# A two-layer hybrid decoder: the split products of two token tiles alternate in the dense pieces

## The chip, the core and the metric

The kernel runs on one NeuronCore of one Trainium2 chip. The metric is the device time of one execution in microseconds, the median over runs.

## The reference, cut to what matters

The program is a two-layer causal decoder over 512 tokens of width 1024, all in float32. Layer 0 mixes with a gated DeltaNet (4 heads) and an HGRN2 (4 heads) behind one input projection; layer 1 mixes with a multi-scale retention. Each mixer has an output projection and a residual, and behind each mixer stands a hierarchical mixture of experts (16 experts, two per token).

```python
h = rms_norm(x, norm_mix_w[layer])
mix = even_mixer(h, ...) if layer % 2 == 0 else retention_mixer(h, ...)
    # even: split_cols(h @ w_in, EVEN_SPLITS), conv + silu on q, k, v, recurrences, ... @ w_out
    # retention: split_cols(h @ w_in, ODD_SPLITS), rotary on q, k, recurrence, ... @ w_out
x = x + mix
h = rms_norm(x, norm_ffn_w[layer])
x = x + hierarchical_moe(h, ...)
```

What the change touches are the dense projections `h @ w_in` and `... @ w_out`.

## The kernel before, in words

**Split products.** Every dense operand is held as two rounded halves, a high and a low one (`wh`, `wl` of the weights, `HTH`, `HTL` of the transposed activations). One product of two float32 tiles is made of three TensorE products, high by high, high by low and low by high, all added into the same PSUM bank. The helper `mm3` (lines 661 to 665) issues them; its three lines are L663, L664 and L665 of the profile. In L663 and L664 the stationary operand is the same one, but each product has a weight load of its own.

**Blocks and pieces.** The projections are cut into 26 blocks of 512 columns (`BLOCKS`, numbers `db` = 0 to 25): 0 to 7 are the even input projection (q, k, v, hf, hi, hq, z, hg), 8 and 9 its output projection, 10 to 21 the odd input projection (rv0, rq0, rk0, rv1, rg0, rg1, then rq1, rk1, rv2, rv3, rg2, rg3), 22 to 25 the odd output projection. A block is done in four pieces `kp`; a piece holds 256 of the 1024 rows of the contraction (`k2` = 0, 1). A block fills the four PSUM banks `ps[:, t, :]`, t = 0 to 3. In q, k, v, hf, hq, rq and rk a bank holds 128 features by 512 tokens (`feature`: the weight is stationary), in the others 128 tokens by 512 columns (the activation is stationary). A piece has 4 tiles x 2 x 3 = 24 products, a block 96.

**Who reads the banks.** Blocks 0 to 7 and the rg blocks are read out of PSUM by ScalarE (semaphore `dense_read["act"]`), the others by VectorE (`dense_read["dve"]`). TensorE tells of a finished tile with `dense_ready`, one increment after the last product of the tile in piece 3. The reader takes the tiles in the order 0 to 3 and increments `dense_read` when it is done with a tile. All blocks use the same four banks, so the first product of block `db` into bank `t` waits until tile `t` of block `db - 1` has been read (L2142).

How long a tile's reading takes differs. In q, k, v ScalarE makes two copies (L1153, and L1154, which releases the bank) and VectorE convolves with L1683 and L1684; the copy of tile t waits for the convolution of tile t - 2, and the silu and, in q and k, the square of tile t - 2 (L1159 to L1165) stand ahead of it on ScalarE. In rq and rk VectorE multiplies each bank by sine and cosine (L1706, and L1707, which releases it). In rv ScalarE copies and VectorE subtracts (L1726 releases). In rg ScalarE reads with a silu (L1208) into two buffers, which VectorE frees (L1733, L1734); VectorE starts when GpSimd has made the head's root (L838), which stands on GpSimd behind a piece's split (L827).

**The order of the work.** `schedule()` is a list written out by hand, and every engine goes through it in order. In it a block is four `("piece", db, kp)` steps with other steps between; where the recurrences need TensorE, pieces are cut into `part`s of two tiles, always (0, 1) or (2, 3). Between blocks 0 and 1 stand the 24 narrow products `ba`, between 1 and 2 `ba_tok`; between 14 and 15, and 20 and 21, stands a retention output `ro`. Blocks 8 and 10, and pieces 2 and 3 of blocks 9 and 25, are not done by `piece` but by `rows` and `outnorm`, which finish one tile at a time; the experts have loops of their own (`gate_up`, 24 products into one bank). These keep using `mm3`.

**Weights.** SyncE loads a piece (512 KB) into a raw buffer, ScalarE rounds it into `wh`, and VectorE or GpSimd subtracts for `wl`. There are four split buffers (`NSPL`); one is free again when TensorE has used the piece (`piece_used`, `dense_ready`).

Of the kernel before, what the change touches and what calls it, by code (L numbers as in the profile page):

```python
# [71 lines left out]
def first_piece(db):  # L72

    return 4 * db + (6 * NE if db >= MOE_AT[0] else 0)
# [71 lines left out]
def evac_engine(db):  # L146
    kind, which, _ = BLOCKS[db]
    return "dve" if kind.endswith("out") or isinstance(which, tuple) and which[0] != "rg" else "act"


def evac_count(db, t):

    return 4 * sum(evac_engine(b) == evac_engine(db) for b in range(db)) + t + 1
# [167 lines left out]
def build(nc, a, out):  # L321
    ctx = ExitStack()
    with ctx:
        def sb(name, shape, dt=F32):
            return ctx.enter_context(nc.sbuf_tensor(name, shape, dt))

        def sem(name):
            return ctx.enter_context(nc.semaphore(name))
# [7 lines left out]
        wh = sb("wh", [P, NSPL, 2, 512], F32R)  # L336
        wl = sb("wl", [P, NSPL, 2, 512], F32R)
        X = sb("x", [P, NT, DM])
        HTH = sb("hT_hi", [P, KD, SEQ], F32R)
        HTL = sb("hT_lo", [P, KD, SEQ], F32R)  # L340
# [18 lines left out]
        ps = ctx.enter_context(nc.psum_tensor("ps", [P, 8, 512], F32))  # L359

        def reg(off, n):
            return ar[:, off:off + n]
# [149 lines left out]
        piece_used, dense_ready = sem("piece_used"), sem("dense_ready")  # L512
        dense_read = {"act": sem("dense_read_act"), "dve": sem("dense_read_dve")}
# [63 lines left out]
        def wait_lo(eng, i):  # L577

            eng.wait_ge(lo_dve if lo_by_dve(i) else lo_pool, lo_count(i))
# [30 lines left out]
        def transposed_of(db):  # L610

            return (HTH2, HTL2) if db in (22, 23) else (HTH, HTL)
# [45 lines left out]
        def cols(T, w=P):  # L658
            return slice(T * w, T * w + w)

        def mm3(dst, lh, ll, rh, rl, first, last):

            nc.tensor.matmul(dst, lh, rh, start=first, stop=False)  # L663
            nc.tensor.matmul(dst, lh, rl, start=False, stop=False)  # L664
            return nc.tensor.matmul(dst, ll, rh, start=False, stop=last)  # L665
# [42 lines left out]
        first = reg(RO + 1576, NE)  # L708
# [1274 lines left out]
        def _(pe):  # L1983
            mm = nc.tensor.matmul
# [122 lines left out]
            def hT_ready(db, t=NT - 1):  # L2107

                last = {0: ("hT", 0), 8: ("yT", 0, 0), 10: ("hT", 2), 22: ("yT", 1, 0), 24: ("yT", 1, 1)}.get(db)
                if last:  # L2110
                    tile_is_read(pe, last + (t, 1))
# [19 lines left out]
            def piece(db, kp, part=tuple(range(NT))):  # L2131
                i = first_piece(db) + kp
                sl = i % NSPL
                kind, which, _c = BLOCKS[db]
                if kp == 0 and part[0] == 0:
                    hT_ready(db)
                pe.wait_ge(hi_done, i + 1)
                wait_lo(pe, i)
                feature = which in ("q", "k", "v", "hf", "hq") or (kind == "odd_in" and which[0] in ("rq", "rk"))
                for t in part:  # L2140
                    if kp == 0 and db > 0:
                        pe.wait_ge(dense_read[evac_engine(db - 1)], evac_count(db - 1, t))  # L2142
                    H, L = transposed_of(db)
                    for k2 in range(2):
                        k = 2 * kp + k2
                        first, last = kp == 0 and k2 == 0, kp == 3 and k2 == 1
                        if feature:

                            ins = mm3(ps[:, t, :], wh[:, sl, k2, cols(t)], wl[:, sl, k2, cols(t)], HTH[:, k, :], HTL[:, k, :], first, last)
                        else:  # L2150
                            ins = mm3(ps[:, t, :], H[:, k, cols(t)], L[:, k, cols(t)], wh[:, sl, k2, :], wl[:, sl, k2, :], first, last)
                    if kp == 3:
                        ins.then_inc(dense_ready, 1)
                if kp < 3 and part[-1] == NT - 1:
                    ins.then_inc(piece_used, 1)

# [376 lines left out]
            for hf in range(2):  # L2533
                ins = mm(ps[:, hf, :], one_row, wrow[:, 512 * hf:512 * hf + 512], start=True, stop=True)
            ins.then_inc(s_("wb0_spread"), 1)
            for step in SCHEDULE:
                k = step[0]
# [14 lines left out]
                elif k == "rows":  # L2552
                    if step[1] != MOE_AT[0]:
                        rows(*step[1:])
                elif k == "piece":
                    piece(step[1], step[2])
                elif k == "part":
                    piece(*step[1:])
                elif k == "tok":
                    tok(step[1], step[2])  # L2560
# [95 lines left out]
```

## Time and profile before

| | |
|---|---|
| Time of the kernel, median of 3 runs | 1202.81 us (1201.9 to 1204.03) |
| Profiled execution, first to last instruction (span) | 1207.7 us |
| TensorE products busy | 1119.9 us (93%), 7019 of them |
| TensorE weight loads busy | 919.5 us (76%), beside the products |
| VectorE busy | 687.4 us (57%) |
| ScalarE busy | 596.7 us (49%) |
| GpSimd busy | 416.2 us (34%) |
| TensorE's granted clock, mean | 0.962 |

The page of the profile lists busy time by engine, the chain of work that ended last, and groups of instructions by line. A timeline has one row for each instruction: its start and its length in microseconds, engine, line, operation, what it writes and reads, and in brackets the idle time before it with what ended it. PE is TensorE, PEld its weight loads, ACT ScalarE, DVE VectorE, POOL GpSimd. A product's length in the records is longer than the distance to the next one's start, since products overlap; the distance between starts is what counts. The profiled execution's span is 4.9 us longer than the median of the timed runs; no other time of that execution is given.

### The profile page before, as it was taken

Reading aid. Unit: us, or ns where it says so; the run is one execution under the profiler, and the core shown is the slowest. Engines: PE = TensorE matmul, PEld = TensorE weight load, DVE = VectorE, ACT = ScalarE, POOL = GpSimd, SP = SyncE. Lnnn points to the kernel's source line nnn. Section 1 sums busy time; section 2 is a strip of 40 time slices with the busy share of each in tenths; the row PEclk is TensorE's granted clock in tenths of the full one; section 3 lists DMA queues with packets and bytes.
Section 4 is the critical chain, followed back from the end, with each engine's and each line's share of the span. In section 5 each row is a group of like instructions: output and inputs, shape, how many; then the busy total and the mean of one; then the engine's idle time right before and its main releaser. Section 6 shows DMA issues by size and latency. Waiting matters only on the chain.

```text
span 1207.7 us, 19553 instructions
## 1 busy us (share of the span) xinstructions
PE 1119.9 (93%) x7019; PEld 919.5 (76%) x7019; DVE 687.4 (57%) x977; ACT 596.7 (49%) x873; POOL 416.2 (34%) x348
## 2 busy tenths in 40 slices
PE   6998999999999699998899999999999996999980
PEld 4786887778788588886778888888888885788870
DVE  3434434358743899995617442453432136999975
ACT  4555234251433489996332433233342233899971
POOL 4343311210123144445253335442334331344442
PEclk8998999999999799999899999999999997999995
DMA  9232311112216599995642222322222363999955
GB/s 253 59 86 55 70 38 37 53 36 72 71 26 228 182 342 378 375 366 210 235 131 88 79 79 78 115 88 73 85 70 88 100 193 115 359 374 377 366 205 217
DMA packets 89283, 194.73 MB, mean 161 GB/s; under 512 B 20157, under 2 KB 21241, under 8 KB 88186
## 3 DMA queue, kind: packets, MB, share of 16 engines
q1 hardware_dynamic: 67562, 159.87, 39.6%
q10 hardware_dynamic: 11856, 17.07, 4.1%
q0 software_dynamic: 9792, 16.80, 3.7%
q8 instruction: 48, 0.79, 0.3%
q14 instruction: 25, 0.20, 0.1%
HBM read 189.50 MB, written 23.07 MB: 176 GB/s over the span
## 4 chain that ended last, share of the span: by engine, by line
PE 86%; DVE 6%; ACT 3%; DMA 2%; issue 2%; POOL 1%; POOLq 0%; SPq 0%; DVEq 0%; ACTq 0%
PE ps L663 25%; PE ps L665 24%; PE ps L664 24%; PE ps L2412 2%; PE ps L2204 2%; PE ps L2057 1%; DMA arena<-y 1%; PE ps L2089 1%; PE ps L2340 1%; DMA arena<-hs,slot_rows 1%; DVE arena L1433 1%; DMA x<-in_x_dram 1%; PE ps L2033 1%; PE ps L2020 1%; PE ps L2482 1%
## 5 line engine op out<-in xcount | busy, mean ns | idle before, releaser
L827 POOL TENSOR_TENSOR wl<-raw,wh 128x1024 fp32r<-128x1024 f32 x98 | 238.5, 2441 | 408.4 <-ACT wh L991 408.1
L663 PE MATMUL ps<-wh,hT_hi 128*128 128x512 f32 x864 | 348.2, 403 | 3.9 <-DVE hT_lo L1886 2.4
L665 PE MATMUL ps<-wh,hT_lo 128*128 128x512 f32 x864 | 339.4, 393 | 0.0
L664 PE MATMUL ps<-wl,hT_hi 128*128 128x512 f32 x864 | 338.9, 392 | 0.0
L991 ACT ACTIVATE wh<-raw 128x1024 fp32r<-128x1024 f32 x116 | 122.7, 1068 | 220.2 <-PE ps L665 201.5
L663 PEld LDWEIGHTS ps<-wh,hT_hi 128*128 128x128 f32 x864 | 163.6, 189 | 39.4 <-issue 4.6
L665 PEld LDWEIGHTS ps<-wh,hT_lo 128*128 128x128 f32 x864 | 163.2, 189 | 34.6
L664 PEld LDWEIGHTS ps<-wl,hT_hi 128*128 128x128 f32 x864 | 163.7, 189 | 30.8
L663 PE MATMUL ps<-hT_hi,wh 128*128 128x512 f32 x288 | 117.6, 408 | 8.8 <-ACT arena L1154 6.0
L1861 DVE TENSOR_TENSOR wl<-arena,wh 128x1024 fp32r<-128x1024 f32 x96 | 114.3, 1223 | 5.0 <-ACT wh L1250 2.8
L1861 DVE TENSOR_TENSOR wl<-raw,wh 128x1024 fp32r<-128x1024 f32 x92 | 109.5, 1224 | 11.4 <-ACT wh L991 4.8
L664 PE MATMUL ps<-hT_lo,wh 128*128 128x512 f32 x288 | 115.0, 399 | 0.0
L665 PE MATMUL ps<-hT_hi,wl 128*128 128x512 f32 x288 | 114.7, 398 | 0.0
L1250 ACT ACTIVATE wh<-arena 128x1024 fp32r<-128x1024 f32 x94 | 98.7, 1070 | 8.8 <-PE ps L665 6.8
L1250 ACT ACTIVATE wh<-raw 128x1024 fp32r<-128x1024 f32 x84 | 88.1, 1072 | 7.1 <-PE ps L665 3.3
L663 PEld LDWEIGHTS ps<-hT_hi,wh 128*128 128x128 f32 x288 | 55.6, 193 | 23.4 <-issue 4.9
L665 PEld LDWEIGHTS ps<-hT_hi,wl 128*128 128x128 f32 x288 | 55.7, 193 | 12.0
L664 PEld LDWEIGHTS ps<-hT_lo,wh 128*128 128x128 f32 x288 | 55.7, 193 | 11.0
L872 POOL COPY cur_rows<-slot_rows 128x1 uint32 (+1 forms) x32 | 8.6, 269 | 136.8 <-PE ps L2412 136.8
L838 POOL TENSOR_TENSOR small<-small 128x4 f32<-128x4 f32 (+1 forms) x10 | 14.5, 1448 | 99.8 <-DVE small L1605 99.8
L1005 ACT ACTIVATE arena<-x 128x1024 f32<-128x1024 f32 x20 | 21.2, 1058 | 48.4 <-DVE x L1415 33.3
L1301 ACT ACTIVATE hT_hi<-ps 128x512 fp32r<-128x512 f32 x64 | 34.7, 595 | 20.2 <-PE ps L2412 18.8
(323 smaller groups left out, 1575.3 us busy)
## 6 DMA issues: line engine op xcount, KB each, us to landing
raw<-in_moe_w_gate_up_dram SPq DMA_DIRECT2D x64, 512.0 KB, 10.7
arena<-in_moe_w_gate_up_dram SPq DMA_DIRECT2D x64, 512.0 KB, 10.3
raw<-in_odd_w_in_dram SPq DMA_DIRECT2D x48, 512.0 KB, 3.7
raw<-in_even_w_in_dram SPq DMA_DIRECT2D x32, 512.0 KB, 4.7
arena<-in_moe_w_down_dram SPq DMA_DIRECT2D x32, 512.0 KB, 11.7
raw<-in_moe_w_down_dram SPq DMA_DIRECT2D x32, 512.0 KB, 14.0
arena<-y ACTq DMA_DIRECT2D x8, 1024.0 KB, 8.4
raw<-in_odd_w_out_dram SPq DMA_DIRECT2D x16, 512.0 KB, 3.5
```

What stands on the lines that cost most here:

```text
L663: nc.tensor.matmul(dst, lh, rh, start=first, stop=False)
L664: nc.tensor.matmul(dst, lh, rl, start=False, stop=False)
L665: return nc.tensor.matmul(dst, ll, rh, start=False, stop=last)
L827: pool.tensor_tensor(columns_of(i, wl[:, i % NSPL, :, :]), raw_columns(i), columns_of(i, wh[:, i % NSPL, :, :]).bitcast(F32), ALU.subtract ...
L838: pool.tensor_tensor(dst, src, mhalf[:, 0:n], ALU.pow).then_inc(on, 1)
L991: act.activation(columns_of(i, wh[:, i % NSPL, :, :]), raw_columns(i), ACT.Copy).then_inc(hi_done, 1)
L1005: A(act.activation(squares(n), X[:, T, :], ACT.Square, scale=DM ** -0.5, accum_out=ss[:, T:T + 1]), s_("norm_ss"))
L1250: act.activation(wh[:, n % NSPL, :, :], raw_at(in_turn(n, it)), ACT.Copy).then_inc(hi_done, 1)
L1301: act.activation(HTH[:, 2 * par + g, :], ps[:, 4 + g, :], ACT.Copy).then_inc(s_("xT_hi"), 1)
L1861: tt(wl[:, n % NSPL, :, :], raw_at(in_turn(n, it)), wh[:, n % NSPL, :, :].bitcast(F32), ALU.subtract).then_inc(lo_dve, 1)
L2204: blocks(name, lambda o, b, n: mm(o, of_block(lh, b, n), of_block(rh, b, n), start=True, stop=True))
L2412: ins = tr(ps[:, 4 + g, cols(j)], xg[:, par, 4 * g + j:DM:KD], ident[:, :])
```

## The change

Inside a piece, the tiles are taken two at a time, and the three products of one `k2` alternate between the two tiles, so that consecutive products go into different banks. The order of a piece was tile by tile, six products each: AAAAAA BBBBBB CCCCCC DDDDDD. It becomes ABABABABABAB CDCDCDCDCDCD. In the first piece of a block, the waits for both tiles of a pair now stand ahead of the pair's first product. The three products of one tile keep their operands and their order, but a product of the other tile now stands between each two. The number of products, weight loads, waits and increments stays what it was; `piece_used` stays behind the last product of a piece.

```diff
-                for t in part:
+                H, L = transposed_of(db)
+                for pair in (part[n:n + 2] for n in range(0, len(part), 2)):
                     if kp == 0 and db > 0:
-                        pe.wait_ge(dense_read[evac_engine(db - 1)], evac_count(db - 1, t))
-                    H, L = transposed_of(db)
+                        for t in pair:
+                            pe.wait_ge(dense_read[evac_engine(db - 1)], evac_count(db - 1, t))
                     for k2 in range(2):
                         k = 2 * kp + k2
                         first, last = kp == 0 and k2 == 0, kp == 3 and k2 == 1
-                        if feature:
-
-                            ins = mm3(ps[:, t, :], wh[:, sl, k2, cols(t)], wl[:, sl, k2, cols(t)], HTH[:, k, :], HTL[:, k, :], first, last)
-                        else:
-                            ins = mm3(ps[:, t, :], H[:, k, cols(t)], L[:, k, cols(t)], wh[:, sl, k2, :], wl[:, sl, k2, :], first, last)
-                    if kp == 3:
-                        ins.then_inc(dense_ready, 1)
+                        for n in range(3):
+                            for t in pair:
+                                if feature:
+                                    w, x = (wl if n == 2 else wh)[:, sl, k2, cols(t)], (HTL if n == 1 else HTH)[:, k, :]
+                                    ins = mm(ps[:, t, :], w, x, start=first and n == 0, stop=last and n == 2)
+                                else:
+                                    x, w = (L if n == 2 else H)[:, k, cols(t)], (wl if n == 1 else wh)[:, sl, k2, :]
+                                    ins = mm(ps[:, t, :], x, w, start=first and n == 0, stop=last and n == 2)
+                                if kp == 3 and k2 == 1 and n == 2:
+                                    ins.then_inc(dense_ready, 1)
```

## Rows read from the trace of the kernel before

**Rows 1.** Page, busy time per engine, and chain of work by engine.
```profile
PE 1119.9 (93%) x7019; PEld 919.5 (76%) x7019; DVE 687.4 (57%) x977; ACT 596.7 (49%) x873; POOL 416.2 (34%) x348
...
PE 86%; DVE 6%; ACT 3%; DMA 2%; issue 2%; POOL 1%; POOLq 0%; SPq 0%; DVEq 0%; ACTq 0%
```

**Rows 2.** Page, groups by line: busy us, mean ns, idle before with releaser.
```profile
L663 PE MATMUL ps<-hT_hi,wh 128*128 128x512 f32 x288 | 117.6, 408 | 8.8 <-ACT arena L1154 6.0
...
L664 PE MATMUL ps<-hT_lo,wh 128*128 128x512 f32 x288 | 115.0, 399 | 0.0
...
L664 PEld LDWEIGHTS ps<-hT_lo,wh 128*128 128x128 f32 x288 | 55.7, 193 | 11.0
```

**Rows 3.** Waits of PE: us in total, times, longest us.
```profile
PE ps L663 <- ACT arena L1154: 6.0, 3, 2.8
...
PE ps L663 <- DVE arena_rounded L1726: 1.3, 1, 1.3
```

**Rows 4.** Timeline (start us, us) of PE: block 11's piece 1 and block 12 begin.
```profile
620.80 0.39 PE L663 MATMUL ps<-hT_hi,wh 128*128 128x512 f32 x1
...
637.12 0.39 PE L663 MATMUL ps<-hT_hi,wh 128*128 128x512 f32 x1
```

**Rows 5.** Timeline of PE, MoE gate_up: two products 15 apart, one bank.
```profile
431.38 0.39 PE L663 MATMUL ps<-wh,hT_hi 128*128 128x512 f32 x1
...
434.78 0.39 PE L663 MATMUL ps<-wh,hT_hi 128*128 128x512 f32 x1
```

**Rows 6.** Timeline of PE, first products of blocks 22 and 23.
```profile
900.96 0.40 PE L663 MATMUL ps<-wh,arena_rounded 128*128 128x512 f32 x1
...
923.27 0.39 PE L663 MATMUL ps<-wh,arena_rounded 128*128 128x512 f32 x1
```

**Rows 7.** Timeline of PE and ACT, block 0 read out, first product of block 1.
```profile
51.72 0.39 PE L663 MATMUL ps<-hT_hi,wh 128*128 128x512 f32 x1
...
52.77 0.60 ACT L1154 ACTIVATE arena<-ps 128x512 f32<-128x512 f32 x1
```

**Rows 8.** Timeline, block 1 read out by ACT, block 2 begun by PE.
```profile
74.60 0.50 PE L663 MATMUL ps<-hT_hi,wh 128*128 128x512 f32 x1
...
78.80 0.60 ACT L1154 ACTIVATE arena<-ps 128x512 f32<-128x512 f32 x1
...
79.44 0.50 PE L663 MATMUL ps<-hT_hi,wh 128*128 128x512 f32 x1 [0.47 <-ACT arena L1154]
```

**Rows 9.** Timeline, block 2 read out by ACT, block 3 begun by PE.
```profile
110.35 0.47 PE L663 MATMUL ps<-hT_hi,wh 128*128 128x512 f32 x1 [2.81 <-ACT arena L1154]
...
110.96 0.60 ACT L1154 ACTIVATE arena<-ps 128x512 f32<-128x512 f32 x1
...
116.05 0.80 PE L663 MATMUL ps<-hT_hi,wh 128*128 128x512 f32 x1 [2.71 <-ACT arena L1154]
...
117.41 0.60 ACT L1154 ACTIVATE arena<-ps 128x512 f32<-128x512 f32 x1
```

**Rows 10.** Windows: stretch, its us, busy us (instructions) per engine, PE clock, DMA.
```profile
116.05:121.33 5.28, 5.28 (x12) 3.84 (x12) 5.02 (x7) 2.99 (x5) 0.00 (x0) 0.50 0.00 0
```

**Rows 11.** Timeline, block 10 read out by DVE, block 11 begun by PE.
```profile
614.42 2.87 DVE L1726 TENSOR_TENSOR arena_rounded<-ps,arena_rounded 128x512 fp32r<-128x512 f32 x4 [9.60 <-ACT arena_rounded L1200]
...
615.26 0.47 PE L663 MATMUL ps<-hT_hi,wh 128*128 128x512 f32 x1 [1.29 <-DVE arena_rounded L1726]
```

**Rows 12.** Timeline of DVE, block 11: first reads of tiles 0 and 1.
```profile
633.34 0.69 DVE L1706 TENSOR_TENSOR arena<-ps,arena 128x512 f32<-128x512 f32 x1 [16.05 <-PE ps L665]
...
635.52 0.69 DVE L1707 TENSOR_TENSOR vnew<-ps,arena 128x512 f32<-128x512 f32 x1
```

**Rows 13.** Timeline, block 15's last read by ACT, block 16 begun by PE.
```profile
745.49 0.39 PE L663 MATMUL ps<-hT_hi,wh 128*128 128x512 f32 x1
...
748.10 0.60 ACT L1208 ACTIVATE arena<-ps 128x512 f32<-128x512 f32 x1 [0.91 <-DVE arena L1734]
```

**Rows 14.** Timeline of ACT, block 21's last read.
```profile
904.21 0.60 ACT L1208 ACTIVATE arena<-ps 128x512 f32<-128x512 f32 x1 [0.92 <-DVE arena L1734]
```

## The prediction

> **What bounds the kernel now.** I read the page first. TensorE's products are busy for 93% of the span, and the chain of work that ended last lies on PE for 86% [rows 1]. The reader is to see that there is hardly any slack beside TensorE: whatever shortens or delays its stream moves the end. Next, the groups by line: the product whose stationary operand is the same as in the product before (L664) has a weight load of its own, 288 for 288, of 193 ns, about the length of the others' loads and under the products [rows 2]. So no reload is saved now that an alternation would lose. Then the waits: PE's own idle time at dense products is small, 6.0 us in three waits for the copies of q, k and v, 1.3 us in one for rv [rows 3].
>
> Then the distances between starts. In block 11, from the first product of piece 1 to the first of block 12, there are 72 products in 637.12 - 620.80 = 16.32 us, 226.7 ns each [rows 4]. In this stretch one product in six goes to another bank than the one before. In the experts' gate_up 15 products into one and the same bank take 434.78 - 431.38 = 3.40 us, also 226.7 ns each [rows 5]. If a product into the same bank cost something that one into another bank does not, block 11 would be faster by a sixth of it. The two agree to the rows' 0.01 us: over 72 products at most 0.02 us, or 0.3 ns for each; times 6, at most some 2 ns for a change of bank.
>
> **The change, part by part.**
>
> *The alternation itself.* It moves 9 blocks with a stationary weight x 96 = 864 products and, of the others, 13 whole blocks and two halves (9 and 25) x 96 = 1344, together 2208. From [rows 4, 5] I take 0 ns for each. Bounds: a gain of 2 ns on the five in six that become changes of bank, 2208 x 5/6 x 2 ns = 3.7 us; a loss up to what the slowest steady stretch shows: block 22 takes (923.27 - 900.96) / 96 = 232.4 ns, 5.7 ns more, for a reason that these rows don't tell [rows 6]; on 2208 products this would be 12.6 us. I take zero since it is the nearest row for most blocks.
>
> The Trainium skill, "TensorE: Matmul & The Clock Gate", section "Back-to-back issue gap", has warm products start every N/2.4 + 2.5 ns, 215.8 ns for 512 columns. The trace does not agree: it has 226.7 ns. By that rule 10.9 ns of each distance are a loss of some kind, and if it were the bank, the change would give back 24 us. [...]
>
> *When a tile is finished.* In piece 3 tile 0 had its last product as the 6th of 24 and has it now as the 11th; tile 2 the 18th and now the 23rd; tiles 1 and 3 stay the 12th and 24th. So the reader of tile 0 and of tile 2 starts 5 x 0.2267 = 1.13 us later.
>
> *When a bank is needed.* In piece 0 the next block needed the banks after 0, 6, 12 and 18 products, 0, 1.36, 2.72 and 4.08 us from its start. Now it needs 0 and 1 at once, and 2 and 3 at 2.72. The waits for tile 1 and tile 3 come 1.36 us sooner. Behind the waiting product stands all of TensorE's work, in order; on the other engines nothing is moved. Each new wait also costs about 0.1 us of restart: the product behind the wait of [rows 8] lasts 0.50 us, one in a steady stretch 0.39 [rows 4].
>
> This is laid beside each boundary between blocks. Where a part or other work lies between them (3 to 8, 9, 14 to 15, 20 to 21), or where the reader takes one operation of 0.7 us for each tile (rv, out), both tiles are read in time: their two reads take 1.4 us, and 12 products leave 2.72.
>
> - Block 0 to 1. Block 1 starts at 51.72, so tiles 2 and 3 are needed at 54.44. ScalarE's last copy ended at 53.37 [rows 7]; its chain hangs on tile 0 and ends 1.13 later, 54.50. With the restart, 0.2 us.
> - Block 1 to 2. Block 2 starts at 74.60. Its last tile began at 79.44, behind the copy that ended at 79.40 [rows 8], and had 6 products to go: piece 0 ended at 79.44 + 0.1 + 1.36 = 80.90. Now tile 3's copy ends at 80.53, and 12 products stand behind it: 80.58 + 0.1 + 2.72 = 83.40. Cost 2.5 us. The work that hid this chain was tile 2's products; they now wait as well.
> - Block 2 to 3. ScalarE comes late for all four tiles, after other work that follows TensorE, so these times don't depend on tile 0. PE started at 110.35 behind the first copy, and waits now for the second, which ends at 111.56. Then the second pair started at 116.05 behind the third copy, and waits now for the fourth, to 118.01 [rows 9]. Those 12 products ran at a granted clock of 0.50 (1.2 GHz of 2.4), 5.28 us [rows 10]. The same 12 start 2.0 us later: 2.0 us. Bounds: at the full clock they would take 2.8 us, which is 0.5 us better than before.
> - Block 10 to 11. PE began at 615.26, after the first of four reads that run from 614.42 to 617.29, 0.72 each [rows 11]. It waits now for the second: 0.7 us.
> - Blocks 11, 12, 16 and 17 (rotary) to the next. VectorE takes two operations for each tile, 4 x 0.725 us for two: from 633.34 to 636.21 [rows 12]. It starts 1.13 later, at 634.47, and is done with tile 1 at 637.34. Block 12 started at 637.12 [rows 4]: 0.3 us with the signal's way, and 0.1 for the restart. Tiles 2 and 3 end 2.9 us after that and are needed 2.8 us after the new start: 0.1 more. 0.5 us x 4 = 2.0 us.
> - Block 15 to 16. The last read ends at 748.70, set by GpSimd's root and VectorE. Block 16 started at 745.49 [rows 13] and had until 749.57; it now needs tile 3 at 748.21: 0.5, with signal and restart 0.7 us.
> - Block 21 to 22. The last read ends at 904.81 [rows 14]; block 22 starts at 900.96 [rows 6] and needs it at 903.75 now: 1.1, with signal and restart 1.3 us.
>
> Sum: 0.2 + 2.5 + 2.0 + 0.7 + 2.0 + 0.7 + 1.3 = 9.4 us.
>
> *The clock.* At the second of these boundaries a new idle time of 3 us appears on TensorE (77.4 to 80.6). Two idle times of nearly that length stand in the trace: after the one of 2.81 us the clock stayed up, around the one of 2.71 it fell to half [rows 9, 10]. At half clock 12 products take 5.28 us rather than 2.8. So 0 to 2.5 us, for a later piece that starts in the same low stretch as much again; I take 1.0. Together 10.4 us.
>
> The profiled execution's span is 1207.7 us and the median of the runs 1202.8. All terms are differences in the span of the one; I add them to the median: 1202.8 + 10.4 = 1213.2 us.
>
> **The rivals.**
>
> *The bank is the 13 ns.* 512 columns at 2.4 GHz are 213.3 ns, and the distance is 226.7. If adding into the bank of the product before cost the 13.3 ns, the change would give back 2208 x 13.3 = 29 us, less the 10.4: 1184 us. It decides from about 5 ns a product on, where the gain passes the waits. For it: something costs 13 ns at full clock. Against it: [rows 4] beside [rows 5]. The change would be faster.
>
> *The waits are absorbed.* In the even layer TensorE also waits at other places (the 2.81 us of [rows 9]), and part of the 4.7 us there might be waited for anyway. Then only the odd layer's 4.7 us and little more remain: 1207.5 us. Against it: ScalarE's late copies themselves follow TensorE's products, so its delay moves them.
>
> *No effect to be measured.* The readers keep up, or the small gain (3.7 us at the bound) and absorbed waits meet: 1203 us. Against it stands the arithmetic of seven places.
>
> *The clock falls more often.* Every new wait sits at a place where TensorE was dense. If two or three further stretches like that of [rows 10] run at half clock, each costs 2.5 us for its 12 products: 1219 us. The Trainium skill, "TensorE: Matmul & The Clock Gate", section "A second HAM failure mode: psum-queue depth-cycling", tells of a kernel that cycles through PSUM banks and whose clock swings with the short idle times between groups. Here the alternation leaves no idle between two products if [rows 4] hold; only the waits at the blocks' starts do.
>
> *Alternating operands cost.* Every load now brings another stationary operand. If the distance grew to block 22's 232.4 ns, the price would be 12.6 us: 1226 us. Against it: the load lies under the product either way [rows 2].
>
> **How the numbers follow.** Forecast 66%, waits absorbed 10%, clock 8%, operands 4%: slower, 88%. No effect 7%. The bank 5%: faster. A difference of 0.2%, 2.4 us, is about what a measurement of this kernel can tell from none. The range leaves out the bank and alternating operands, most of no effect and the upper half of the clock: 1207 to 1219 us.
>
> **What would show it.** In the profile after, PE's waits at dense products should grow from 7 to about 17 us, behind L1154, L1707, L1726 and L1208, in the second tile of each pair; at 77 us an idle time of 3 us. The distance in block 11 should stay at 226.7 ns. It would be wrong if the distance in the dense pieces went down (the bank) or up, or if PE's idle time there grew and the span did not follow.

## The result and the profile after

The changed kernel takes 1214.49 us (median of 5 runs, 1213.68 to 1221.1), the kernel before 1202.81 us beside it; the ratio is 1.0104, 95% interval 1.0083 to 1.0125. The change makes the kernel slower by 11.7 us between the medians, 12.5 us (10.0 to 15.0) by the ratio. The forecast was 1213.2 us. Where an experiment below gives a difference in us, it is its ratio less one, times the time of the kernel before.

The profiled execution after took 1221.1 us, with a span of 1219.3 us, against 1207.7 before: 11.6 us more, the same difference as between the medians. The span before lies 4.9 us above the median of its times, the span after 4.8. Both traces are thus of executions that were somewhat long, by about as much.

The page after, busy time and chain by engine (before: [rows 1]):

```profile
PE 1126.1 (92%) x7019; PEld 920.8 (76%) x7019; DVE 685.3 (56%) x977; ACT 597.8 (49%) x873; POOL 412.0 (34%) x348
...
PE 84%; DVE 7%; ACT 3%; DMA 2%; issue 2%; POOL 1%; POOLq 0%; DVEq 0%; SPq 0%; ACTq 0%
```

The same 7019 products are busy 6 us longer while their share falls: TensorE both waits more and, in places, runs at the lower clock. The waits of TensorE at the banks, after (us in total, times, longest; before: [rows 3]):

```profile
PE ps L2152 <- ACT arena L1154: 8.4, 3, 4.2
...
PE ps L2152 <- DVE arena_rounded L1726: 2.0, 1, 2.0
...
PE ps L2155 <- ACT arena L1208: 1.0, 1, 1.0
...
PE ps L2152 <- ACT arena L1208: 0.5, 1, 0.5
PE ps L2155 <- DVE vnew L1707: 0.4, 2, 0.2
PE ps L2152 <- DVE vnew L1707: 0.4, 2, 0.2
```

L2152 and L2155 are the two product lines of the new code. Before, 7.3 us stood here; now 12.7, less than the 17 that the prediction gave for this sign: much of the price of a boundary is products that now stand behind the wait, restarts and the clock, and none of these is idle time. Six boundaries where TensorE had not waited now hold it up: the two behind rg blocks (L1208) and the four behind rotary ones (L1707), each at the place that the prediction names.

The alternation itself, in block 11 (timeline of TensorE after; a row joins two products, one for each bank; before: [rows 4]):

```profile
627.67 0.61 PE L2152 MATMUL ps<-hT_hi,wh 128*128 128x512 f32 x2
...
643.08 0.62 PE L2152 MATMUL ps<-hT_lo,wh 128*128 128x512 f32 x2
643.54 0.61 PE L2152 MATMUL ps<-hT_hi,wl 128*128 128x512 f32 x2
644.36 0.70 PE L2152 MATMUL ps<-hT_hi,wh 128*128 128x512 f32 x2 [0.20 <-DVE vnew L1707]
...
647.25 0.70 PE L2152 MATMUL ps<-hT_hi,wh 128*128 128x512 f32 x2
```

From 627.67 to 643.08 there are 68 products in 15.41 us, 226.6 ns each, as before. Every product now goes to another bank than the one before it, and nothing became faster or slower by that. The two products of the row at 643.54 end the block; the next one would start at 643.54 + 2 x 0.227 = 643.99 and starts at 644.36. What it waits for stands in the timeline of VectorE after (before: [rows 12]):

```profile
641.34 0.69 DVE L1706 TENSOR_TENSOR arena<-ps,arena 128x512 f32<-128x512 f32 x1 [19.52 <-PE ps L2152]
...
643.52 0.69 DVE L1707 TENSOR_TENSOR vnew<-ps,arena 128x512 f32<-128x512 f32 x1
```

The second tile is read until 644.21. Its wait used to come 1.36 us further on.

### The profile page after: what moved, and what is told of

It reads as the page before. It is cut to its first block, busy times and chain, and to the rows that moved or that the text cites. A ratio compares the mean times of both kernels' runs of the same rounds, so it can differ in the third digit from the quotient of the medians.

```text
span 1219.3 us, 19597 instructions
## 1 busy us (share of the span) xinstructions
PE 1126.1 (92%) x7019; PEld 920.8 (76%) x7019; DVE 685.3 (56%) x977; ACT 597.8 (49%) x873; POOL 412.0 (34%) x348
## 4 chain that ended last, share of the span: by engine, by line
PE 84%; DVE 7%; ACT 3%; DMA 2%; issue 2%; POOL 1%; POOLq 0%; DVEq 0%; SPq 0%; ACTq 0%
PE ps L2155 24%; PE ps L2152 15%; PE ps L663 10%; PE ps L665 10%; PE ps L664 10%; PE ps L2416 2%; PE ps L2208 2%; PE ps L2057 1%; DMA arena<-y 1%; PE ps L2089 1%; PE ps L2344 1%; DVE arena L1433 1%; PE ps L2020 1%; DMA arena<-hs,slot_rows 1%; POOL wl L827 1%
## 5 line engine op out<-in xcount | busy, mean ns | idle before, releaser
L991 ACT ACTIVATE wh<-raw 128x1024 fp32r<-128x1024 f32 x116 | 122.9, 1068 | 225.9 <-PE ps L2155 122.4
L663 PE MATMUL ps<-wh,hT_hi 128*128 128x512 f32 x480 | 195.6, 408 | 4.2 <-DVE hT_lo L1886 2.4
L665 PE MATMUL ps<-wh,hT_lo 128*128 128x512 f32 x480 | 189.3, 394 | 0.0
L664 PE MATMUL ps<-wl,hT_hi 128*128 128x512 f32 x480 | 188.7, 393 | 0.0
L2155 PE MATMUL ps<-wh,hT_hi 128*128 128x512 f32 x384 | 121.5, 398 | 0.4 <-DVE vnew L1707 0.4
L2155 PE MATMUL ps<-wl,hT_hi 128*128 128x512 f32 x384 | 118.5, 390 | 0.0
L2155 PE MATMUL ps<-wh,hT_lo 128*128 128x512 f32 x384 | 118.5, 390 | 0.0
L1861 DVE TENSOR_TENSOR wl<-raw,wh 128x1024 fp32r<-128x1024 f32 x92 | 109.5, 1223 | 10.4 <-ACT wh L991 4.8
L663 PEld LDWEIGHTS ps<-wh,hT_hi 128*128 128x128 f32 x480 | 91.4, 190 | 22.6 <-issue 3.0
L2152 PE MATMUL ps<-hT_hi,wh 128*128 128x512 f32 x288 | 95.9, 416 | 12.9 <-ACT arena L1154 8.4
L2152 PE MATMUL ps<-hT_hi,wl 128*128 128x512 f32 x288 | 92.8, 405 | 0.0
L2152 PE MATMUL ps<-hT_lo,wh 128*128 128x512 f32 x288 | 92.7, 404 | 0.0
L2155 PEld LDWEIGHTS ps<-wh,hT_lo 128*128 128x128 f32 x384 | 72.1, 188 | 15.3
L2155 PEld LDWEIGHTS ps<-wl,hT_hi 128*128 128x128 f32 x384 | 72.1, 188 | 15.3
L2155 PEld LDWEIGHTS ps<-wh,hT_hi 128*128 128x128 f32 x384 | 69.7, 188 | 17.2 <-issue 2.9
L2152 PEld LDWEIGHTS ps<-hT_hi,wh 128*128 128x128 f32 x288 | 54.5, 197 | 28.2 <-issue 8.1
```

What stands on the lines that cost most here:

```text
L991: act.activation(columns_of(i, wh[:, i % NSPL, :, :]), raw_columns(i), ACT.Copy).then_inc(hi_done, 1)
L1861: tt(wl[:, n % NSPL, :, :], raw_at(in_turn(n, it)), wh[:, n % NSPL, :, :].bitcast(F32), ALU.subtract).then_inc(lo_dve, 1)
L2152: ins = mm(ps[:, t, :], w, x, start=first and n == 0, stop=last and n == 2)
L2155: ins = mm(ps[:, t, :], x, w, start=first and n == 0, stop=last and n == 2)
```

## The block boundaries, one by one

To see where the 11.6 us lie I compared the start of each block's last product in the two traces. What a boundary adds to this difference is what it costs:

| boundary | forecast, us | trace after, us |
|---|---|---|
| start of the program to the end of block 0 | none | -1.4 |
| 0 to 1 | 0.2 | 0.0 |
| 1 to 2 | 2.5, and 1.0 for the clock | 5.2 |
| 2 to 3 | 2.0 | 0.8 |
| 10 to 11 | 0.7 | 2.3 |
| four rotary | 4 x 0.5 | 4 x 0.66 |
| 15 to 16 | 0.7 | 0.75 |
| 21 to 22 | 1.3 | 1.3 |
| all others together | 0 | 0.0 |
| sum | 10.4 | 11.6 |

The two even entries, 1 to 2 and 2 to 3, are the least certain. In five traces of kernels whose work up to there waits as before (pieces 1 and 2 alone in its two forms, layer 1 alone in its two forms, and block 10 read earlier), they come out as 0.0 to 1.7 and -2.1 to -1.3, by falls of the clock alone. The first line and parts of the even ones are the clock: TensorE came up to the full clock 2.5 us earlier in the trace after, and lost it at other places later. The odd layer has four boundary kinds, and three of them came out within 0.2 us.

Block 1 to 2, after (timeline of TensorE and ScalarE, then a window: stretch, its us, busy us of PE, PEld, DVE, ACT, POOL, PE clock; before: [rows 8]):

```profile
73.19 0.73 PE L2152 MATMUL ps<-hT_hi,wh 128*128 128x512 f32 x2
...
77.89 0.60 ACT L1154 ACTIVATE arena<-ps 128x512 f32<-128x512 f32 x1
...
78.63 1.11 PE L2152 MATMUL ps<-hT_hi,wh 128*128 128x512 f32 x2 [2.42 <-ACT arena L1154]
```

```profile
78.63:83.00 4.37, 4.37 (x12) 3.31 (x12) 3.24 (x9) 3.08 (x5) 0.00 (x0) 0.61 0.00 0
```

The idle time of 2.4 us is the new one. Behind it the clock fell: 12 products took 4.4 us, not 2.8, and the block lost more in two further falls, at 85.5 and 95.8 us; before, it had one, at 91.4. In the window the clock stands at 0.61 of full. The wait alone cost 2.0 us: TensorE would have gone on at 76.01 (73.19 + 0.1 + 2.72) and went on at 78.63, 2.62 later; before, tile 3 alone was held up, by 0.66 (to 79.44 from 74.60 + 0.1 + 4.08).

Block 10 to 11, after (timeline of VectorE and TensorE, then a window; before: [rows 11]):

```profile
618.96 2.87 DVE L1726 TENSOR_TENSOR arena_rounded<-ps,arena_rounded 128x512 fp32r<-128x512 f32 x4 [9.60 <-ACT arena_rounded L1200]
...
620.52 0.70 PE L2152 MATMUL ps<-hT_hi,wh 128*128 128x512 f32 x2 [2.01 <-DVE arena_rounded L1726]
```

```profile
621.50:624.80 3.30, 3.30 (x9) 2.52 (x8) 0.32 (x1) 0.45 (x1) 3.30 (x2) 0.50 0.74 202
```

Four reads of 0.72 us; TensorE began behind the first and begins now behind the second, 2.01 rather than 1.29 us idle. That is the 0.7 us of the forecast. Then the clock stands at 0.50 of full, 1.2 GHz, from 621.4 to 624.8, and costs 1.6 us more. Before, no fall followed.

## The experiments

Theory A: the alternation is free; the earlier waits and the later finish of tiles 0 and 2 cost what the read times say, and the longer idle times bring falls of the clock. Theory B: alternating banks or operands cost each product something. Theory C: alternating banks save something, which larger waits hide. Each ratio is against the kernel before, timed beside it on the same chip.

**Pieces 1 and 2 alone.** Edit: `size = 2 if kp in (1, 2) else 1`, tiles taken `size` at a time.

> The products alternate only in pieces 1 and 2 of each block, where no bank is awaited and no tile is finished: 1104 of the 2208 products. Theory A (only waits and the clock cost, the alternation itself is free): no change, 1202.8 us within 1, distance of 226.7 ns. Theory B (an alternating bank or stationary operand costs something for each product, 11.7 us / 2208 = 5.3 ns): half of it, +5.9 us. Theory C (the bank of the product before costs time, hidden in the whole change behind larger waits): faster, -1 us or more.

Measured: 1203.96 us, ratio 1.0001 (0.9990 to 1.0012). Half of all alternating products, and no change. B (5.9 us) falls. Of C, a gain of more than 1.2 us is excluded.

**Piece 3 alone.** Edit: `size = 2 if kp == 3 else 1`.

> The products alternate only in piece 3, where tiles are finished: tiles 0 and 2 are finished 1.13 us later, but every bank is awaited one by one as before. Theory A: only block 1 to 2 feels it, where a wait stood already; +0.5 to +1.1 us. Theory B: 552 products x 5.3 ns, +2.9 us.

Measured: 1205.40 us, ratio 1.0014 (1.0001 to 1.0026), 1.7 us. The interval holds A's value as well as B's (piece 3 has 528 alternating products, not 552, so 2.8 us). In the trace block 1 to 2 costs 0.5 us, the lower end of A, and no boundary of the odd layer costs anything.

**Piece 0 alone.** Edit: `size = 2 if kp == 0 else 1`.

> The products alternate only in piece 0, so that both banks of a pair are awaited ahead of it; tiles are finished as before. Theory A: block 1 to 2 +1.4, 2 to 3 +2.0, 10 to 11 +0.7, 15 to 16 +0.7, 21 to 22 +1.3, the rotary blocks 0 (their reads end in time if they start in time): +6.1 us, and 0 to 4 for falls of the clock behind the longer idle times; I take +8, 1211 us. Theory B: +2.9 us and evenly spread.

Measured: 1212.77 us, ratio 1.0071 (1.0052 to 1.0089), 8.5 us. Its waits at the banks:

```profile
PE ps L2153 <- ACT arena L1154: 7.1, 3, 4.2
...
PE ps L2156 <- ACT arena L1208: 1.0, 1, 1.0
...
PE ps L2153 <- ACT arena L1208: 0.5, 1, 0.5
```

The rg waits are there as in the whole change; the rotary ones (L1707) are not. They need both halves of the change, the later finish and the earlier wait, as the prediction's numbers say: 0.22 us late, of which the later finish brings 1.13 and the earlier wait 1.36.

**No alternation, only the waits moved.** Edit against the changed kernel: one tile at a time, so the order of before, with

```diff
                     if kp == 0 and db > 0:
-                        for t in pair:
+                        for t in ((pair[0], pair[0] + 1) if pair[0] % 2 == 0 else ()):
                             pe.wait_ge(dense_read[evac_engine(db - 1)], evac_count(db - 1, t))
```

> The products stand in the order of before, tile by tile, and only the waits of piece 0 are moved: both tiles of a pair are awaited ahead of its first product. Theory A: the same as with the alternation in piece 0 (+6.1 and the clock), within 1 us of it, since the waits are the same. Theory B: no change, 1202.8 us, since nothing alternates.

Measured: 1210.14 us, ratio 1.0056 (1.0032 to 1.0080), 6.7 us. Its rg waits have the same 1.0 and 0.5 us as the fence above:

```profile
PE ps L2153 <- ACT arena L1154: 7.9, 3, 4.2
...
PE ps L2156 <- ACT arena L1208: 1.0, 1, 1.0
...
PE ps L2153 <- ACT arena L1208: 0.5, 1, 0.5
```

By the ratios about half of the loss comes without a single product alternating (0.0056 of 0.0104; by the intervals, from a quarter to nearly all). It lies 1.8 us under piece 0 alone, where 1 us was allowed, but the intervals overlap.

**Layer 1 alone.** Edit: `size = 2 if db >= 10 else 1`.

> The change in layer 1 alone (blocks 10 to 25). Theory A, from the traces before and after: 10 to 11 0.7 and a fall of the clock 1.6, four rotary boundaries 2.6, 15 to 16 0.7, 21 to 22 1.3: +7.0 us, 1209.8; without the fall of the clock +5.4, 1208.2. Theory B: 1056 of the 2208 products and two halves, about half of 11.7, +5.9 us, without idle time of TensorE.

Measured: 1210.99 us, ratio 1.0047 (1.0031 to 1.0063), 5.7 us. By its trace the boundaries from 10 on cost 2.4, 4 x 0.66, 0.75 and 1.3 us, as in the whole change. They add up to 7.0 us, within the interval. Layer 1 has 1392 of the 2208 alternating products, more than its expectation reckoned with, so that B would give 7.4 us, and the time alone does not exclude it; the trace does, since the difference grows at these boundaries and nowhere between them.

**Block 1 to 2 alone.** Edit: `size = 2 if (db, kp) in ((1, 3), (2, 0)) else 1`.

> The change only in piece 3 of block 1 and piece 0 of block 2. Theory A: the copies end 0.5 later and 12 products stand behind them, not 6: +2.0 us, and 0 to 3 for the clock, as the idle time of 2.4 us comes up again; 1205 to 1208 us, I take 1206.5. Theory B: 48 products, +0.3 us.

Measured: 1207.35 us, ratio 1.0022 (1.0010 to 1.0034), 2.7 us, from 48 of the 2208 products. The idle time is there again, at the second pair:

```profile
80.14 0.70 PE L2153 MATMUL ps<-hT_hi,wh 128*128 128x512 f32 x2 [2.43 <-ACT arena L1154]
```

**The changed kernel with added products in its idle times.** Edit: at four pairs, ahead of the wait, `mm(tile(name), wh[:, sl, 0, cols(0)], HTH[:, 0, :], start=True, stop=True)`, 9, 16, 13 and 7 times, into the bank of the next side tile.

> The changed kernel with added products whose result nobody reads, in the four longest idle times ahead of a dense pair (block 2 second pair 9, block 3 first pair 16 and second pair 13, block 11 first pair 7), into a free bank, short enough to end before the wait does. They should keep the clock up and delay nothing. Theory A: the falls of the clock at 78 to 89, 116 to 126 and 621 us go or shrink, -3 to -7 us against the changed kernel: 1209 us, and the waits of the sum (9.4 us) stay. If the clock had no part: 1214.5 us or more.

Measured: ratio 1.0076 (1.0055 to 1.0097), median 1214.87 us. In its trace no fall of the clock lies between 27 and 327 us nor at 620, and the boundary 10 to 11 costs 0.76 us in place of 2.3. But my 1209 us, 5.5 us less than the changed kernel, is a ratio of 1.0051 and lies just under the interval: a miss, if a narrow one. And the interval overlaps with that of the changed kernel (1.0083 to 1.0125), so that a gain is not shown either. That the clock cost the changed kernel time is shown in the traces; how much of the 11.7 us it is, is not shown by the times.

**The kernel before with added products ahead of block 3.** Edit: the same, 11 and 11 times, at the pairs that wait.

> The kernel of before with 11 added products, whose result nobody reads, in each of its two idle times of 2.8 and 2.7 us ahead of block 3. Theory A: the fall of the clock at 115.32 goes, and the 12 products behind it take 2.8 instead of 5.3 us: -2.4 us, 1200.4 us, faster than both kernels. If the clock does not depend on these idle times: 1202.8 us.

Measured: 1204.09 us, ratio 0.9997 (0.9985 to 1.0009). My 2.4 us is outside the interval: a miss. The trace has the fall gone; a window of it over the second idle time, which at [rows 9] had no product in 2.71 us:

```profile
113.00:116.00 3.00, 2.76 (x13) 1.99 (x12) 1.83 (x4) 2.89 (x5) 0.00 (x0) 1.00 0.00 0
```

Its piece ends 2.1 us earlier than in the profiled execution before. But layer 1 alone, whose even layer is that of before, shows a fall there of half that length and the same 2.1 us without any added product. One trace's fall is thus not what the median run has there: the kernel before loses less at this place than its profiled execution did. Falls at half clock differ in place and length from one execution to the next, by up to 7 us at the end of block 10 between traces of kernels that wait for the same up to there (before, and the two with pieces 1 and 2 alone).

**All four tiles alternate in pieces 0 and 3.** Edit: `size = 4 if kp in (0, 3) and len(part) == NT else 1`.

> Suspected cost enlarged: in pieces 0 and 3 that are issued whole, all four tiles alternate product by product (ABCDABCD...), so all four banks are awaited ahead of a block and all tiles finish in the last four products; pieces 1 and 2 as before. Theory A, from the read times of the trace before: a boundary costs what reading all four tiles takes after the last product: rotary 5.9 us x 4, rv 3.6 x 3, rg (15 and 21) 4.3 x 2, out (22, 23, 24) 3.0 x 3, block 10 2.2, even blocks 0, 1 and 2 about 5, 8 and 2: +69 us; and where the idle time is 3 us or more the clock falls, 1.7 us each at some 12 places, +20. About 1290 us. Theory B (5.3 ns for each alternating product): some 1000 products, +5 us.

Measured: 1300.71 us, ratio 1.0795 (1.0767 to 1.0823), 95.7 us where 88 were expected. The waits at the banks:

```profile
PE ps L2153 <- ACT arena L1154: 22.6, 3, 10.6
PE ps L2153 <- DVE arena L1707: 10.7, 2, 5.4
PE ps L2156 <- DVE arena L1707: 10.7, 2, 5.4
...
PE ps L2156 <- ACT wh L991: 9.4, 3, 3.1
PE ps L2156 <- DVE x L1739: 8.2, 4, 2.4
...
PE ps L2156 <- ACT arena L1208: 4.0, 1, 4.0
PE ps L2153 <- ACT arena L1208: 4.0, 1, 4.0
...
PE ps L2153 <- ACT wh L991: 3.5, 1, 3.5
```

Now even the fast readers are late (L1739, one addition of 0.7 us for each tile). Behind the four rv blocks the wait is put down to ScalarE's rounding of a weight piece (L991), which stands behind its copies of the banks; VectorE's read of the last bank ended 0.01 to 0.1 us before it, so the two can't be told apart there. A rotary boundary in the trace costs 7.0 to 8.5 us, of which 5.4 is the wait and most of the rest the clock behind it:

```profile
665.24 2.04 PE L2153 MATMUL ps<-hT_hi,wh 128*128 128x512 f32 x4 [5.37 <-DVE arena L1707]
```

```profile
665.30:671.30 6.00, 6.00 (x14) 4.69 (x15) 5.76 (x8) 3.68 (x5) 1.31 (x1) 0.50 0.01 1
```

The same reckoning that gave 9.4 us for two tiles gives nearly 90 for four, and holds within a tenth. That is the strongest support for theory A.

**All four alternate in pieces 1 and 2.** Edit: `size = 4 if kp in (1, 2) and len(part) == NT else 1`.

> The four tiles alternate product by product in pieces 1 and 2 alone, where nothing is awaited and nothing finished. Theory A: no change against before, within 1 us, and 226.7 ns between starts. Theory B: +5 us. Theory C (a bank needs more than one product's distance to show a gain): faster.

Measured: 1203.41 us, ratio 0.9993 (0.9980 to 1.0006). Block 11 in its trace (a row joins four products):

```profile
616.52 1.07 PE L2153 MATMUL ps<-hT_hi,wh 128*128 128x512 f32 x4
...
621.96 1.07 PE L2153 MATMUL ps<-hT_hi,wh 128*128 128x512 f32 x4
```

24 products in 5.44 us: 226.7 ns again, with three other banks between two products into one.

**Layer 1 alone, with 7 added products ahead of block 11.**

> The change in layer 1 alone, as measured before at 1.0047 of the kernel of before, with 7 added products, whose result nobody reads, in the idle time ahead of block 11. Theory A: the fall of the clock behind that idle time goes, which cost 1.6 us in the trace after and in three others: 1.0034, about 1.6 us less. If the clock had no part there: 1.0047.

Measured: 1209.17 us, ratio 1.0042 (1.0027 to 1.0057), against 1.0047 without. The difference expected, 1.6 us, can't be told in the times. In the trace it is clear:

```profile
607.40 1.78 PE L2147 MATMUL ps<-hT_hi,wh 128*128 128x512 f32 x7
609.58 0.70 PE L2158 MATMUL ps<-hT_hi,wh 128*128 128x512 f32 x2 [0.40 <-DVE arena_rounded L1726]
```

```profile
605.00:613.00 8.00, 7.60 (x34) 5.88 (x33) 2.77 (x4) 5.65 (x7) 8.00 (x4) 1.00 0.48 133
```

The clock stays at 1.00 and the boundary costs 0.75 us, the price of the wait alone. In all four traces that await the second bank here without added products (the whole change, piece 0, waits only, layer 1) it costs 2.3 to 2.4 us.

**The kernel before, with block 10 read earlier.** Here the existing wait of 1.3 us at this place [rows 11] is taken away at its source: ScalarE's copies stood behind three weight splits. Edit:

```diff
                 elif k in ("piece", "part", "rows"):
+                    if step == ("rows", 10, NT - 1):
+                        evac(10, (0, 1, 2))
                     for i in splits_at(step):
                         hi(i)
...
-                        evac(step[1])
+                        evac(step[1], (3,) if step[1] == 10 else tuple(range(4)))
```

> The kernel of before, in which ScalarE copies tiles 0 to 2 of block 10 as they are finished, ahead of the three weight splits behind which they stood, so that VectorE can release their banks before block 11 begins. If a wait at a block's start costs what it lasts (theory A), the 1.3 us of idle time before block 11 and 0.1 of restart go: -1.4 us, ratio 0.9988, and faster than both kernels by about that. If such waits are made up later: no change, 1.0000.

Measured: 1203.45 us beside 1204.00, ratio 0.9991 (0.9976 to 1.0006). The trace shows the wait gone, block 11 begins one distance behind block 10's last product:

```profile
605.59 0.39 PE L665 MATMUL ps<-wh,hT_lo 128*128 128x512 f32 x1
605.81 0.43 PE L663 MATMUL ps<-hT_hi,wh 128*128 128x512 f32 x1
```

Block 11's last product comes 1.47 us earlier against block 10's than before. The interval holds the expected 0.9988 and 1 as well, so the saving is shown at this boundary of the trace and not in the time.

## Why the prediction was right, and where a term was off

**The alternation is free:** right. 226.7 ns before, 226.6 after, in two-way and four-way form, and two timed nulls. Block 22's distance stayed too: 232.4 ns in its pieces 1 to 3, before and after. The rival that the bank is the 13 ns above 512 / 2.4 GHz is refuted, and so is the one that alternating operands cost. What the 13 ns are stays open. The Trainium skill's 215.8 ns ("TensorE: Matmul & The Clock Gate", "Back-to-back issue gap") was met in no dense stretch looked at here. That section calls its formula the gap of a single product by itself, which the prediction left out, so the 10.9 ns above it need not be a loss.

**The two shifts (1.13 us later finished, 1.36 us sooner awaited):** right, and their place too. All new waits stand where the prediction put them, and no other reader became late. What was too large is the idle time: 17 us were named and 12.7 came, since the 17 took the whole 9.4 us of cost for idle time. The one at block 1 to 2 was 2.4 us and not 3.

**Rotary boundaries, 0.5 us each:** mechanism right, term too small, 0.66. VectorE was late by the 0.22 us that the working gave. The term had one restart in it and little for the second; there are two, at 644.36 and at 647.25, where rows last 0.70 and not 0.61.

**Block 0 to 1, 0.2 us:** measured 0.0. **Block 1 to 2, wait 2.5 us:** measured 2.0. Both terms took ScalarE's last copy to be 1.13 us later because its chain begins with tile 0. Between the traces it moved by 0.5 us against its block, at both boundaries. The reason stands on VectorE. Before, its first convolution step lay beside a GpSimd split; after, it begins when the split is over (timelines of GpSimd and VectorE at block 1's read-out, first the kernel before, then after):

```profile
69.44 2.41 POOL L827 TENSOR_TENSOR wl<-raw,wh 128x1024 fp32r<-128x1024 f32 x1 [3.04 <-ACT wh L991]
...
71.02 2.16 DVE L1683 SCALAR_TENSOR_TENSOR arena<-arena,vec 128x511 f32<-128x511 f32 x2 [14.51 <-ACT arena L1154]
```

```profile
68.03 2.40 POOL L827 TENSOR_TENSOR wl<-raw,wh 128x1024 fp32r<-128x1024 f32 x1 [3.04 <-ACT wh L991]
...
70.75 1.53 DVE L1683 SCALAR_TENSOR_TENSOR arena<-arena,vec 128x511 f32<-128x511 f32 x2 [15.13 <-ACT arena L1154]
```

Two steps took 2.16 us beside the split and 1.53 without: 0.6 of the 1.13 us was given back. The trace of block 1 to 2 alone has both cases: its first convolution step lasts 1.36 us at block 0's read-out, which begins as before, and 0.75 at block 1's, which begins later. No run takes the split itself away, so that it is the cause is read from these traces and not tested.

**Block 2 to 3, 2.0 us:** too large for the wait by itself. With no fall of the clock in block 3's first piece, its second piece begins 18.95 us behind block 2's last product in the changed kernel with added products, and 17.50 in the kernel before with added products: 1.5 us. The term came from a stretch at half clock, where tile 3's own wait for the fourth copy was hidden behind slow products. In the traces before and after it is 0.8, by the different falls.

**The clock, 1.0 us at one place:** its mechanism was right and its place only half. It fell at block 1 to 2 as allowed for, but cost about 3 us in this trace (the 5.2 less the wait's 2.0), and also at block 10 to 11 (1.6 us), for which the prediction had no clock term; the idle time there grew from 1.3 to 2.0 us. The fall there, 3.4 us long, cost 1.6 us and not the 2.5 that the prediction set for one. Against this the clock gave 1.2 us back at block 2 to 3 and 1.4 us at the start. That the sum came out near is in part luck, these offsetting each other. The waits alone, as the traces have them (0.0, 2.0, 1.5, 0.7, 2.6, 0.75 and 1.3), add up to 8.9 us, near the forecast's 9.4 and to the 9.1 us (6.6 to 11.7) by which the changed kernel with added products was slower. The rest of the 11.7 us goes to the clock by the traces; no time shows its size. The rival of more falls (8%) was thus partly true; its 1219 us was not reached.

**Waits absorbed:** refuted. Block 1 to 2 alone costs 2.7 us (1.2 to 4.1), and the whole change twice what layer 1 alone does. A wait at a block's start is not made up later: in the trace after, the difference stays the same from block 3 to block 10 to within 0.1 us and from block 22 to 25 as well.

## What to carry to other kernels

Where several accumulators share one set of banks with the next round, finishing them one after another and taking them up in the same order gives each reader a whole round's slack; interleaving them takes slack away at both ends, and the price is read beforehand from two numbers, when the last tile of a group is finished and when the reader is done with it. Interleave, if at all, only in the middle of an accumulation, and ask first whether a change of bank shows in the distances between starts: here one product in six changed bank already, at no cost and no gain. When small idle times are new on TensorE, lay the clock's fall beside each, from several traces and not from one.

## What the runs showed of the hardware

The distance between dense fp32r products of 512 columns is 226.7 ns at the full clock in block 11 and gate_up, whether the bank is the same as in the product before, one of two, or one of four. An idle time of 1.3 us ahead of block 11 brought no fall of the clock in any trace with it; one of 2.0 us brought a fall of 3.4 us length in four of four, and none where 7 products filled it. Half-clock stretches differ in number and place between executions that wait alike: of the 23 timed executions of the kernel before beside the four-tile runs, the three longest (1208.8 to 1209.2 us, median 1203.8) had a mean granted clock of 0.961 to 0.963, and the others 0.966 to 0.973.
